# Chunks 32 to 47 of an expert-weight stream fetched as 2 MiB units instead of 1 MiB halves

## The edit

The range of chunks fetched by halves ends at 31 instead of 47. Of chunks 32 to 47, twelve now come as six units of 2 MiB: 32+34, 33+35, 36+38, 37+39, 44+46 and 45+47. Chunks 41 and 42, whose partners are kept aside, stay halves of 1 MiB, in the order 42, 41, as `load` has it outside the range. The list of chunks put aside is unchanged.

```diff
-BY_HALF = range(RING, 3 * RING)
+BY_HALF = range(RING, 2 * RING)
```

## What the kernel has to compute

```python
h = rmsnorm(x, norm1_g[l])
proj = h @ w_in[l]
...
x = x + jnp.concatenate([o_rec, o_pool], axis=-1) @ w_out[l]
h = rmsnorm(x, norm2_g[l])
x = x + moe(h, router_w[l], router_b[l], w_gate[l], b_gate[l], w_up[l], b_up[l], w_down[l], b_down[l])
...
# in moe, for each block of rows of one expert:
gt = jnp.minimum(xb @ w_g[e] + b_g[e], SWIGLU_LIMIT)
up = jnp.clip(xb @ w_u[e] + b_u[e], -SWIGLU_LIMIT, SWIGLU_LIMIT)
act = (up + 1.0) * (gt * jax.nn.sigmoid(SWIGLU_ALPHA * gt))
return act @ w_d[e] + b_d[e]
```

## Baseline

| | before |
|---|---|
| median of the timed runs | 1049.39 us |
| profiled execution, its own time | 1048.56 us |
| its span | 1046.8 us |
| PE busy | 975.9 us, 93% |
| HBM read | 419.73 MB, 402 GB/s over the span |
| GB/s in slices 3 to 10 of 40 (26.17 us each) | 318 95 275 378 422 410 423 428 |
| GB/s in slices 20 to 30 | 430 428 428 430 428 430 428 428 429 430 428 |
| 2 MiB fetches, w_gate, w_up, w_down: issue to landing, median | 26.9, 26.4, 26.9 us |

### One profiled run, no edit

The page is one execution under the profiler, slowest core; times in us unless marked ns, Lnnn a source line. Parts: engine busy times, 40 slices in busy tenths (PEclk is TensorE's granted clock), DMA queues, the critical chain, the costliest instruction groups (busy, mean ns, idle before and its releaser), DMA issues.

```text
span 1046.8 us, 12083 instructions
## 1 busy us (share of the span) xinstructions
PE 975.9 (93%) x4950; PEld 423.7 (40%) x4950; DVE 253.1 (24%) x498; ACT 106.7 (10%) x166; POOL 16.1 (2%) x25
## 2 busy tenths in 40 slices
PE   9999999999999898897989898997989898999987
PEld 8675534343434242433334242434324242434322
DVE  2564442222222122212112122212112112213111
ACT  2332310001000000001000100001000100001002
POOL 1000010100000000000000000000000000000000
PEclk9999999999999999999999999999999999999999
DMA  9972799999999999999999999999999999999996
GB/s 315 403 318 95 275 378 422 410 423 428 428 429 429 426 429 428 431 427 428 428 430 428 428 430 428 430 428 428 429 430 428 428 430 428 430 422 423 421 419 232
DMA packets 47374, 421.20 MB, mean 402 GB/s; under 512 B 7409, under 2 KB 10353, under 8 KB 19826
## 3 DMA queue, kind: packets, MB, share of 16 engines
q1 hardware_dynamic: 41104, 413.94, 94.4%
q10 hardware_dynamic: 6242, 6.85, 2.1%
HBM read 419.73 MB, written 1.05 MB: 402 GB/s over the span
## 4 chain that ended last, share of the span: by engine, by line
PE 65%; DMA 32%; ACT 1%; issue 1%; DVE 1%; SPq 0%; POOL 0%; DVEq 0%; ACTq 0%; POOLq 0%
PE bank L629 64%; DMA ring<-in_w_up 29%; DMA ring<-in_w_down 2%; ACT work L587 1%; PE bank L1015 1%; DMA x<-in_x 0%; SPq L321 0%; DVE work L1098 0%; PE bank L1003 0%; DVE work L1426 0%; ACT work L471 0%; PE bank L775 0%; PE bank L643 0%; ACT work L621 0%; ACT work L614 0%
## 5 line engine op out<-in xcount | busy, mean ns | idle before, releaser
L629 PE MATMUL bank<-ring,work 128*64 128x512 f32 (+1 forms) x3208 | 748.6, 602 | 59.8 <-DMA ring<-in_w_up 41.7
L629 PEld LDWEIGHTS bank<-ring,work 128*64 128x64 f32 (+1 forms) x3208 | 257.7, 141 | 517.5 <-issue 516.9
L629 PE MATMUL bank<-work 128*32 128x32 f32 (+4 forms) x624 | 75.4, 299 | 2.1 <-POOL work L433 1.8
L1379 DVE TENSOR_SCALAR work<-bank 128x512 f32<-128x512 f32 x32 | 22.1, 692 | 209.7 <-PE bank L629 209.7
L1415 DVE COPY work<-bank 128x512 f32<-128x512 f32 x15 | 10.4, 691 | 237.6 <-PE bank L629 237.6
L629 PEld LDWEIGHTS bank<-work,hn 128*128 128x128 f32 x512 | 58.6, 192 | 12.2 <-issue 12.2
L629 PE MATMUL bank<-work,hn 128*128 128x128 f32 x512 | 61.9, 279 | 0.0
L629 PEld LDWEIGHTS bank<-work 128*32 128x32 f32 (+3 forms) x624 | 37.3, 139 | 43.3 <-issue 40.8
L1402 DVE TENSOR_SCALAR work<-bank 128x512 f32<-128x512 f32 x32 | 22.1, 692 | 94.7 <-PE bank L629 94.6
L1421 DVE TENSOR_TENSOR x<-bank,x 128x512 f32<-128x512 f32 x60 | 41.5, 692 | 11.1 <-PE bank L629 11.0
L629 PE MATMUL bank<-work,ring 128*128 128x256 f32 x192 | 42.2, 380 | 0.0
(11 more groups left out here) (150 smaller groups left out, 247.6 us busy)
## 6 DMA issues: line engine op xcount, KB each, us to landing
ring<-in_w_gate SPq DMA_DIRECT2D x56, 2048.0 KB, 26.9
ring<-in_w_up SPq DMA_DIRECT2D x52, 2048.0 KB, 26.4
ring<-in_w_down SPq DMA_DIRECT2D x50, 2048.0 KB, 26.9
ring<-in_w_up SPq DMA_DIRECT2D x22, 1024.0 KB, 26.8
ring<-in_w_down SPq DMA_DIRECT2D x20, 1024.0 KB, 8.7
ring<-in_w_gate SPq DMA_DIRECT2D x15, 1024.0 KB, 26.9
ring<-in_w_in SPq DMA_DIRECT2D x4, 2048.0 KB, 21.3
ring<-in_w_out SPq DMA_DIRECT2D x2, 2048.0 KB, 21.3
```

What stands on the lines that cost most here:

```text
L629: return pe.matmul(o, l, r, start=first, stop=last)
L1379: dve.tensor_scalar(by_row(gt, h), in_rows(bank[h][:]), LIMIT, None, ALU.min)\
```

## Timing with the edit

The edit hardly moved the run time (+0.28%).

The kernel with the change takes 1052.74 us (median of 8 runs, 1051.62 to 1053.40), the kernel before beside it 1049.77 us (8 runs, 1048.56 to 1050.79): a ratio of 1.0028, 95% interval 1.0018 to 1.0039, which is +3.0 us (1.9 to 4.1).

The account below looks back on a forecast made before the run. The prediction took the unbroken DMA stream of weights to set the end, with TensorE stalling nowhere. Its terms, -0.3 for longer packets, +1.6 for the gap and +0.1 for later units, gave +1.4 us: 1050.8 us, range 1049.2 to 1052.2.

Parts of the forecast that it names:

- direction: Whole kernel: slower by 1.4 us; chance of slower by over 0.2% 0.22, within 0.2% 0.74, faster by over 0.2% 0.04.
- The stream sets the end, TensorE stalls nowhere near the change: From chunks 32 to 47 on: unbroken weight stream, so lost DMA time returns at the end; TensorE has 20 us to spare.
- The queue runs dry before the first unit: At unit 32+34: earlier fetches done near 173 us, issue possible only at 172.87 us with nothing behind it in the queue.
- That gap costs 1.6 us: At unit 32+34: slow restart of a dry queue, some 1.4 us, with what follows perhaps 1.8; taken as 1.6 us.
- The later units cost 0 to 0.5 us more, taken as 0.1: Chunk 41 behind 42 and unit 44+46 issued late: 0 to 0.5 us more, 0.1 in the sum; 36+38 and 37+39 nothing.
- Longer packets save 0.3 us: Over the 12.58 MB in 2 MiB units: 427 GB/s instead of 422, saving about 0.3 us, perhaps 0.5.
- The larger gain that I held possible: Chunks 32 to 47, opposite case: queue doesn't run dry, longer packets give 429 GB/s against about 414; 1048.4 us, no separate chance.

## Review

### Why the prediction was wrong in size and right in direction

The main cause of the 3.0 us is the late issue. A fetch of 2 MiB (a unit) waits until both of its slots are free, so chunks 32 and 33 are issued 3.4 us later than before, when most of the 16 DMA engines have already run out of work. The engines move 524 KB in 4 us where 1712 KB would fit, and the stream of weights, which has no slack, ends later by about that much. With all the fetches of chunks 32 to 47 left at 1 MiB (halves) and rows of 8192 bytes, and only their issue moved to the moments and the order of the change, the same hole opened (638 KB in 4 us) and the kernel was 2.1 us (1.2 to 3.0) slower, against 3.0 (1.9 to 4.1) for the change. With only chunks 32 to 35 as units, and the rest as before, it was 1.6 us (0.7 to 2.6) slower.

Point by point:

- *The stream sets the end, TensorE stalls nowhere near the change.* Right. TensorE is busy in every microsecond of 171 to 177 us and waits for no fetch up to 305 us. The lost time first shows in its pace between 310 and 366 us, where the slots come free 2.7 us later than before once the 0.67 us by which the two fronts differ is taken off.
- *The queue runs dry before the first unit.* Right, and it is the main cause.
- *That gap costs 1.6 us.* This is the step that failed; it measured 2.8 over 172 to 176 us, and 2.9 with the microsecond ahead. I had taken 1.6 us from the restart alone, which had cost 1.4 to 1.8 us when the queue started from empty at 125 us, and had put nothing on the time before the issue. The restart was right: from the issue at 173.54 to 176 us the trace is missing 1.7 us of transfers, and with halves issued late 1.6. What was missing in the sum is the part before the issue, 1.2 us (377, 164 and 33 GB/s over 171 to 173.5). I had dated the end of the old transfers at 173 us from the landing of chunk 32, less the 2.5 us of its own bytes. As the landing of chunk 31 that date was right (161.22 + 12.0 = 173.2 us in the kernel before), but I took the engines to work at full rate up to it. They run out one after another over the last 2 us, and the landing is only the end of the slowest, reported 0.5 us after its last packet (173.71 and 174.2 us after the change). The Trainium skill, "DMA: Bandwidth & Descriptors", section "Anatomy of one DMA — SWDGE (gpsimd) path", puts a fixed 2 us on a DMA issued through GpSimd, most of it between the last byte and the signal. On SyncE's queue here it is the other way round: 1.0 us from the issue to the first packet, 0.5 us from the end of the last one to the signal.
- *The later units cost 0 to 0.5 us more, taken as 0.1.* Near enough in the net, and by luck, for reasons I hadn't seen. The second hole, at 199 to 202 us, is 0.9 us deep, but the kernel before loses 0.4 us at 196 and 0.4 us at 206 to thin spots of its own (344 GB/s each), and these are nearly filled (422 and 401 GB/s). With the first hole closed by going back to halves for chunks 32 to 35 alone, nothing was won: 3.0 us slower (1.9 to 4.2), with holes at 182, 192 and 198 us that hadn't been there or had been smaller.
- *Longer packets save 0.3 us.* About right in size. Between 178 and 188 us, with no hole, the change moves 431 GB/s and the kernel with the same issue times and only halves 427; 1% of the 29.5 us that these chunks take is 0.3 us. The kernel before moves 421 there, and why it is slower than the late halves isn't shown. The larger gain that I held possible, 429 GB/s against about 414, was too large for the packets. 414 is what the kernel before moves over 176 to 199 us with a thin spot, 344 at 196 to 198, in it; with that left out it is (23 x 414 - 2 x 344) / 21 = 421.
- *The range, 1049.2 to 1052.2.* Too narrow on the slow side by 0.5 us. The gap rested on one moment at which the old transfers end, in a queue that was short by about a microsecond; a hole of 2.8 us belonged inside the range.

What stays open: whether the 2 MiB form adds anything to its late issue. The change costs 0.9 us more than the late halves, the transfers missing differ by 0.3 us, and the intervals overlap.

### What to carry to other kernels

Where a DMA stream sets the end, what counts for each fetch is how much work lies in the queue when it is issued, not how early it is before its data is needed: here TensorE waited for none of the late chunks, and their late issue alone still cost 2.1 us. Count that work to the moment when the first DMA engine runs out, some 2 us before the landing, and leave room for the restart; a unit issued 2.9 us before its predecessor's landing cost 0.9 us of transfers, one issued 0.6 us before it cost 2.8 us. A bigger unit, which has to wait for more room, asks for a deep queue: later in this kernel units take 26.9 us from issue to landing, and the stream holds 428 GB/s. That the switch from halves to units belongs behind the point where the queue has grown deep is argued from this; no run moved it further back.

### What the runs showed of the hardware

- The 16 DMA engines don't finish a stream together. Behind the last fetch in the queue the busy share fell over some 2 us (0.91, 0.39, 0.08 in the microseconds from 171, 172 and 173), while a packet of 8192 bytes took 0.31 us throughout.
- A transfer's signal comes about 0.5 us after the end of its last packet: chunk 31 landed at 174.2 us, its last packet ended at 173.7.
- After the next issue an empty queue stays without data for 1.0 us (issue at 173.54, nothing up to 174.5), and its first packets are slow, 1.5 us each instead of 0.61. It is back at full rate about 2.5 us after the issue, and 1.7 us of transfers are lost from the issue on with rows of 16384 bytes, 1.6 with rows of 8192.
- On the way up the DMA share, which counts a packet where it starts, is no measure of the rate: 1.30 at 229 GB/s, 0.36 at 98.
- A DMA share near 1.0 doesn't show a stream at full rate. The kernel before reads 1.01 over 170 to 220 us at 417 GB/s and has two spots of 344; at 196 to 198 us the share is 0.99, with packets of 8192 bytes that take 0.38 us instead of 0.31. The rate in windows of 1 to 2 us is what shows them.
- Rows of 16384 bytes moved 1% faster than rows of 8192 fetched in the same order: 431 and 427 GB/s over the same 10 us.
